# One load of two 64-row blocks for the first row tile of x, in a hybrid mLSTM / HGRN2 / RWKV-7 layer

## The edit

`given` returns, for the first row tile, one piece of 128 rows in place of two of 64. The source is DRAM rows 0 to 159 seen as two blocks of 80, of which the first 64 rows of each are taken: 2 x 64 rows x 2048. `X_LOADS[0]`, the number of loads that a waiter counts for this tile, goes from 2 to 1.

```diff
         def given(t, rows):
 
             pieces = []
             for a, b, at in ((0, NS, 0), (NS, KEPT, C0), (KEPT, T, NS)):
                 lo, hi = max(a, P * t), min(b, P * t + rows)
                 if lo < hi:
                     pieces.append((lo - P * t, hi - P * t, x_all[at + lo - a:at + hi - a, :]))
+            if t == 0:
+                return [(0, P, x_all[0:2 * C0, :].rearrange("(a b) n -> a b n", a=2)[:, 0:NS, :])]
             return pieces
```

## What the kernel has to compute

```python
def rmsnorm(x, g):
    xf = f32(x)
    y = xf * lax.rsqrt(jnp.mean(xf * xf, axis=-1, keepdims=True) + EPS)
    return (y * f32(g)).astype(x.dtype)

def layer(x, p, lb, state, segments):
    ...
    h = rmsnorm(x, p['norm_pre'])
    proj = h @ p['w_in']
    pa, pb, pc, pg = split_cols(proj, (A_COLS, B_COLS, C_COLS, G_COLS))
    ya, (c, n, m) = mlstm_branch(pa, p, (c, n, m), segments)
    yb, s_h = hgrn_branch(pb, p, lb, s_h, segments)
    yc, shift, s_r = rwkv_branch(pc, p, shift, s_r)
    ga, gb, gc = split_cols(jax.nn.sigmoid(f32(pg)), G_SIZES)
    merged = (ga * (ya.astype(dt) @ p['w_proj_a']) + gb * (yb.astype(dt) @ p['w_proj_b'])
              + gc * (yc.astype(dt) @ p['w_proj_c']))
    y = merged.astype(dt) @ p['w_out']
    return x + rmsnorm(y, p['norm_post']), ...
```

## The kernel as it stood

| | before |
|---|---|
| median of 3 runs | 2357.26 us |
| the profiled execution, time | 2360.98 us |
| the profiled execution, span | 2358.4 us |
| TensorE matmul busy | 2303.0 us (98%) |
| VectorE busy | 1289.3 us (55%) |
| ScalarE busy | 791.1 us (34%) |
| share of the chain that ended last: TensorE | 84% |
| the same: DMA | 3% |

### One profiled run, no edit

One profiled execution on the slowest core, in us unless ns is written; L12 is line 12 of the kernel. 1 busy time (PEld: TensorE's weight loads), 2 busy tenths in 40 slices (PEclk: granted clock), 3 DMA queues, 4 the chain that ended last, 5 costly groups with the idle time before them and its releaser, 6 DMA issues.

```text
span 2358.4 us, 46096 instructions
## 1 busy us (share of the span) xinstructions
PE 2303.0 (98%) x19261; PEld 2222.7 (94%) x19261; DVE 1289.3 (55%) x1966; ACT 791.1 (34%) x1179; POOL 47.8 (2%) x71
## 2 busy tenths in 40 slices
PE   6999999999999999999999999999999999999997
PEld 5999999999999999989989989899999999999997
DVE  4444434487767766636536537355655654445354
ACT  5321221233333333324234233243333342334443
POOL 0000001000000000000000000000000000000000
PEclk9999999999999999999999999999999999999999
DMA  5312212133333334112012121141222244445465
GB/s 172 124 67 80 88 62 79 67 105 123 112 123 131 107 129 152 60 47 98 30 53 97 48 81 46 47 153 57 87 85 70 95 146 169 142 138 179 142 209 183
DMA packets 64150, 246.64 MB, mean 105 GB/s; under 512 B 8722, under 2 KB 16068, under 8 KB 45636
## 3 DMA queue, kind: packets, MB, share of 16 engines
q1 hardware_dynamic: 64020, 244.69, 30.0%
HBM read 214.49 MB, written 30.17 MB: 104 GB/s over the span
## 4 chain that ended last, share of the span: by engine, by line
PE 84%; DVE 6%; issue 3%; DMA 3%; ACT 2%; SPq 1%; DVEq 0%; POOL 0%; ACTq 0%; POOLq 0%
PE acc L937 47%; PE acc L1099 10%; PE acc L1468 6%; PE branch L1099 5%; PE branch L1193 2%; PE branch L1468 2%; DMA w_raw<-in_w_stream 2%; PE branch L1231 2%; DVE w_lo L1976 1%; ACT w_hi L1515 1%; PE branch L1186 1%; PE branch L1376 1%; DMA scratch<-in_x_all 1%; PE branch L1044 0%; DVE scratch L2365 0%
## 5 line engine op out<-in xcount | busy, mean ns | idle before, releaser
L937 PE MATMUL acc<-act_hi,w_hi 128*128 128x320 f32 (+3 forms) x3328 | 1018.6, 306 | 10.8 <-DVE w_lo L1976 7.9
L937 PE MATMUL acc<-act_lo,w_hi 128*128 128x320 f32 (+3 forms) x3328 | 986.7, 296 | 0.0
L937 PE MATMUL acc<-act_hi,w_lo 128*128 128x320 f32 (+3 forms) x3328 | 986.1, 296 | 0.0
L937 PEld LDWEIGHTS acc<-act_hi,w_hi 128*128 128x128 f32 x3328 | 627.5, 189 | 27.8 <-DVE w_lo L1976 9.6
L937 PEld LDWEIGHTS acc<-act_lo,w_hi 128*128 128x128 f32 x3328 | 627.6, 189 | 0.7
L937 PEld LDWEIGHTS acc<-act_hi,w_lo 128*128 128x128 f32 x3328 | 627.2, 188 | 0.0
L1976 DVE TENSOR_TENSOR w_lo<-w_raw,w_hi 128x2048 fp32r<-128x2048 f32 x135 | 309.1, 2289 | 276.5 <-ACT w_hi L1515 273.9
L1515 ACT ACTIVATE w_hi<-w_raw 128x2048 fp32r<-128x2048 f32 x135 | 258.7, 1916 | 183.2 <-PE branch L1468 119.6
L1468 PE MATMUL acc<-act_lo,w_hi 128*128 128x288 f32 x384 | 113.2, 295 | 0.0
L1468 PE MATMUL acc<-act_hi,w_hi 128*128 128x288 f32 x384 | 113.1, 295 | 0.0
L1468 PE MATMUL acc<-act_hi,w_lo 128*128 128x288 f32 x384 | 112.9, 294 | 0.0
(11 more groups left out here) (445 smaller groups left out, 3290.6 us busy)
## 6 DMA issues: line engine op xcount, KB each, us to landing
w_raw<-in_w_stream SPq DMA_DIRECT2D x136, 1024.0 KB, 4.9
w_raw<-in_w_stream SPq DMA_DIRECT2D x68, 512.0 KB, 6.0
gate_logits<-gate_out SPq DMA_DIRECT2D x48, 288.0 KB, 2.2
scratch<-gate_logits SPq DMA_DIRECT2D x48, 288.0 KB, 3.1
scratch<-in_x_all SPq DMA_DIRECT2D x9, 512.0 KB, 6.5
branch_rows<-branch_out SPq DMA_DIRECT2D x16, 288.0 KB, 2.2
scratch<-in_x_all SPq DMA_DIRECT2D x3, 1024.0 KB, 10.1
out_y_prompt<-scratch SPq DMA_DIRECT2D x6, 512.0 KB, 3.0
```

Of the source, the lines that this page charges most:

```text
L937: last = mm(acc[s][:, at:at + hi - lo], a[:, s, w], b[:, k, lo:hi], start=(k == order[0] and a is whi and b is xh), stop=(k == order[-1] a ...
```

## On the chip

Slower: a run takes 1.2% more time than it did.

| | before | after |
|---|---|---|
| median, same chip | 2356.74 us (4 runs) | 2383.46 us (4 runs) |
| lowest to highest | 2353.36 to 2357.93 us | 2382.96 to 2384.17 us |
| span of the profiled execution | 2358.4 us | 2381.0 us |
| TensorE matmul busy | 2303.0 us | 2300.7 us |
| square sum of the first row tile begins | 8.61 us | 36.46 us |

The ratio is 1.0119, 95% interval [1.0107, 1.0131]: slower by 26.7 us. About the whole of it is there before the first product (52.33 - 25.68 = 26.65 us). The two profiled executions differ by only 22.6 us in span, because that of the kernel before was a long one (2360.98 us, against 2353.36 to 2357.93 us for the timed ones): behind its first product it took 2332.7 us, where the changed kernel took 2328.7 us and the traces of the six experiments 2325.3 to 2327.8 us.

The account below looks back on a forecast made before the run. TensorE bounds the kernel, but the change acts earlier, on loads of x: first tile near 22.3 us, fourth near 30.1, last square sum near 32.2 instead of 19.84, so +12.4 us; forecast 2369.5 us, range 2361 to 2376.

Parts of the forecast that it names:

- the engine count: First row tile's joined load: assumed dealt along its source's slowest dimension, which counts 2, so two engines, not 16.
- the sum: Start of the kernel: first tile's landing, constants, three full tiles and a square put the last square sum +12.4 us later.
- The path to the end: Before TensorE begins: loads of x, then ScalarE's square sums; whatever moves the last tile moves the end, no slack seen.
- the term for the first tile: Two-engine load of x: 0.52 MB each at 26.4 GB/s takes 19.9 us, landing near 22.3 us, not 8.6.
- The other terms: Behind the first tile: constants 0.3 us, three full tiles 2.5 us each, the fourth tile's square 2.1 us.
- The way to the other side: First tile's load dealt over all 16 engines at 422 GB/s: gives back 2.4 us, ends at 2354.9 us.

## Looking back

### Why the prediction failed in size though the engine count was right

The change made the kernel 26.7 us slower (2383.46 against 2356.74 us; ratio 1.0119 [1.0107, 1.0131]); 12.4 us had been predicted, with a range from 2361 to 2376 us (the sum makes 2357.26 + 12.4 = 2369.7 us, the forecast said 2369.5). The direction was right, the size was not.

**The main cause** is that the one load with two blocks of 64 rows runs on two DMA engines of 16. With that load alone in the queue the DMA share was 0.13, which is 2/16, at 54 GB/s. Four blocks of 32 rows alone gave 0.25, which is 4/16, and with eight blocks of 16 rows 0.50 was left at the end of the loads, which is 8/16. With gaps of another size and 16 blocks of 8 rows, the kernel was back at its old time (ratio 1.000 [0.999, 1.001]). The prediction had assumed that a load is dealt along the slowest dimension of its source, so two engines for two blocks. No row of before showed it; the three shares agree with it for 2, 4 and 8 blocks.

**The path to the end** was read rightly: loads of x, then ScalarE's square sum of each row tile, then the first products. These began 26.65 us later (52.33 against 25.68 us) and the end came 26.7 us later, so hardly anything absorbed the delay. That the two agree to a tenth is in part luck, as the profiled execution of the kernel before took 4 us more behind that point than that of the changed kernel. The other row tiles' parts on the two engines followed every 2.5 us, as the sum had it (ScalarE began the tiles at 36.46, 39.16, 41.63 and 44.09 us). At 26.4 GB/s an engine's part of a tile, 66 KB, takes just these 2.5 us, so the two engines had moved hardly anything of these tiles before the first was in.

**The step that failed** is the term for the first tile in the sum: one engine moves 26.4 GB/s, so 0.52 MB takes 19.9 us and the tile lands near 22.3 us. The rate came from a stretch in which all 16 engines were busy on 128-partition loads (share 1.02 at 422 GB/s). With nothing else asked for before the tile was in, it was right: 27 GB/s per engine, and the tile was there at 23.6 us. With the other loads behind it, the tile was there only at 36.46 us: 0.52 MB in the 34.3 us from about 2.2 us on is 15.3 GB/s per engine. In the last 3.4 us of these, when the other engines had nothing left, the two moved 26.5 GB/s each (53 together), so in the 31 us before about 14 each, an estimate from these rows. From 5 to 18 us all engines were busy (share 1.03) and moved 244 GB/s together, 15.2 each as a mean of all 16, where 422 had been read before. So the landing of the first tile was 14.2 us later than the sum had it, and that is nearly the whole miss: 26.7 is 12.4 plus 14.3. (The other terms are off by 0.1 us together: the tiles came a little closer, and the last one, which the sum had in by then, let ScalarE wait 0.4 us.)

**That the loads behind cause it** is shown by holding them back: with SyncE waiting for the first tile before it asked for anything else, the kernel lost 18.3 us against the kernel before, 8.4 us less than the 26.7 us without the wait. SyncE's long issues behind the two-block load (17.10 us for five) aren't the reason: with four blocks they took 3.30 us, and the tile still came at 30.7 us where 17.1 us were enough with the load alone. Why engines that work on different loads slow each other is not shown. What the runs say of it: each packet takes longer. With the two-block load alone a row of x is one packet of 8 KB (126 packets for 1.03 MB from 3 to 23 us); share x 16 engines x 8 KB / rate gives 0.32 us per packet for the two-block load alone, 0.55 us in the changed kernel from 5 to 18 us, and 0.77 us with four blocks (share 0.97 at 165 GB/s). The four engines made 9.2 GB/s each beside the others and 21 alone. With eight blocks the rate was full for 3 us after the blocks had landed (426 GB/s) and then fell to 152 GB/s for 4 us.

**The way to the other side**, which had been put at 2.4 us less, was that the load would be dealt over 16 engines and so run at 422 GB/s. Having all engines busy isn't enough: the form with 16 blocks had them all busy and ran at 213 GB/s, and gained nothing. Only 128 consecutive rows as a plain two-dimensional load ran at 410 GB/s and took the 2.4 us off (2353.37 against 2355.74 us, ratio 0.999 [0.998, 0.9999]); it loads rows that the layer doesn't want there. Whether the leading dimension or the gaps of the 16 blocks make the difference, no run separates, and no row shows which engine wrote which partition.

### What to carry to other kernels

Before two loads are joined into one, look at the slowest dimension of the joined one: a block count of 2, 4 or 8 in front of the source left the load to that many of the 16 DMA engines here, and cost 27, 23 and 13 us for one megabyte with other loads behind it. When such a load stands ahead of others in a queue, don't price it at the rate of an undisturbed engine: here all engines together fell from 422 to 244 GB/s, and the load itself took 34.3 us where it took 21.4 us alone. The DMA share of a stretch in which the load was alone, times 16, gave the number of its engines here (0.13 for two blocks, 0.25 for four). A share near 1 doesn't say that the rate is full: it stood beside 165, 213, 244 and 422 GB/s in these runs.

### What the runs showed of the hardware

- One engine moved 27 GB/s when two worked alone, 21 GB/s when four did. Beside other loads, with all 16 busy, an engine of the two-block load moved about 15 GB/s, and one of four or eight blocks about 9 GB/s.
- A load on two engines held up the engine that issues: SyncE needed 17.10 us for the five issues behind it, against 2.52 us before, and 2.68 us when the load had landed first. Behind the loads on four and eight engines the same five took 3.30 and 3.52 us.
- Asking for everything 21.7 us later, after the slow load, gave a faster kernel (+18.3 us) than asking at once (+26.7 us).
- A load with 16 blocks of 8 rows and a plain one of 128 rows, of the same bytes into the same partitions, ran at 213 and 410 GB/s.
